# Attention over eight heads: a second buffer of turned probabilities, and the products with values moved behind the next head's context scores

### What is the reference?

```python
def mla_attend(q_nope, q_rope, ckv, k_rope, w_uk, w_uv, w_o):
    b, nk, _ = ckv.shape
    k_nope = (ckv @ w_uk).reshape(b, nk, MLA_H, D_NOPE)      # MLA_H 8, D_NOPE 128
    v = (ckv @ w_uv).reshape(b, nk, MLA_H, D_V)              # D_V 128
    s = (jnp.einsum('bqhd,bkhd->bhqk', q_nope, k_nope)
         + jnp.einsum('bqhr,bkr->bhqk', q_rope, k_rope)).astype(jnp.float32) * MLA_SCALE
    p = jax.nn.softmax(s, axis=-1).astype(v.dtype)
    o = jnp.einsum('bhqk,bkhd->bqhd', p, v)
    return o.reshape(b, -1, MLA_H * D_V) @ w_o

# in the layer:
op = mla_attend(qn_p, qr_p, ckv_p, kr_p, mla_w_uk[j], mla_w_uv[j], mla_w_o[j])   # 128 queries, 128 keys
...
os_ = mla_attend(qn_s, qr_s, ckv_all, kr_all, mla_w_uk[j], mla_w_uv[j], mla_w_o[j])  # 512 queries, 640 keys
```

### What does the change do?

There are two buffers of turned latent probabilities, used by turns from head to head; the first lies where `sq`, `root` and `rstd` lie, which the items do not use. ScalarE's copy of a head's first turn waits for the products of the head before the last one, no longer for those of the last one. TensorE's products of head h - 1 stand behind scores(5h + 4) and ahead of turn(5h + 3), and no longer behind turn(5h). VectorE's `take_values` of head h - 1 stands behind maximum(5h + 5), and no longer behind maximum(5h + 2). The last head's products and `take_values` stay at the end.

```diff
-        pt_lat = place("pt_lat", [P, 5, LAT])
+        pt_lat = [place("pt_lat0", [P, 5, LAT], at=sq_at), place("pt_lat1", [P, 5, LAT])]
...
                     for i, kt in enumerate((0, 1, 2, 3, 5)):
-                        pe.matmul(pm[:, 0:LAT], vk[:, kt, h * P:(h + 1) * P], pt_lat[:, i, :],
+                        pe.matmul(pm[:, 0:LAT], vk[:, kt, h * P:(h + 1) * P], pt_lat[h % 2][:, i, :],
                                   start=(i == 0), stop=(i == 4))
...
                 for n in range(n_items):
                     if n + 1 < n_items:
                         scores(n + 1)
+                    if n % 5 == 3 and n > 5:
+                        values(n // 5 - 1)
                     turn(n)
-                    if n % 5 == 0 and n:
-                        values(n // 5 - 1)
                 values(MH - 1)
...
-                    if q == 0 and h:
-                        act.wait_ge(pv_done, h)
-                    act.activation(pt_lat[:, 0:4, q * P:(q + 1) * P], st[:, 0, :].rearrange("p (k n) -> p k n", k=4),
+                    if q == 0 and h > 1:
+                        act.wait_ge(pv_done, h - 1)
+                    act.activation(pt_lat[h % 2][:, 0:4, q * P:(q + 1) * P], st[:, 0, :].rearrange("p (k n) -> p k n", k=4),
                                    ACT.Copy)
-                    act.activation(pt_lat[:, 4, q * P:(q + 1) * P], st[:, 1, 0:P], ACT.Copy).then_inc(turned_copied, 1)
+                    act.activation(pt_lat[h % 2][:, 4, q * P:(q + 1) * P], st[:, 1, 0:P], ACT.Copy).then_inc(turned_copied, 1)
...
                     if n + 1 < n_items:
                         maximum(n + 1)
-                    if n % 5 == 1 and n > 5:
+                    if n % 5 == 4 and n > 5:
                         take_values(n // 5 - 1)
```

### What does the profiler show before the change?

How to read it: one execution, slowest core, us unless ns; L and a number is a source line. 1 busy time by engine, 2 the same in 40 slices (tenths; PEclk the granted TensorE clock), 3 DMA queues, 4 the chain that set the end, 5 groups by cost and what they waited for, 6 DMA issues and landing times.

```text
span 3873.3 us, 67086 instructions
## 1 busy us (share of the span) xinstructions
PE 3490.6 (90%) x24914; PEld 3232.6 (83%) x24914; DVE 2095.7 (54%) x3521; ACT 1322.9 (34%) x2244; POOL 1294.9 (33%) x577
## 2 busy tenths in 40 slices
PE   4899999999999988983699999999998698999998
PEld 2689999898899977962588888889997576789997
DVE  8553674564356558388676766435654554341113
ACT  2253224414422254374233322442224223443223
POOL 0255334545533344302300000553335210454334
PEclk9999999999999999976799999999999799999999
DMA  6434554433454433466121110345443210343223
GB/s 222 137 120 148 189 195 142 120 92 115 131 179 169 149 110 117 134 207 206 51 60 53 54 58 27 123 131 177 166 151 117 63 36 1 93 126 97 74 73 116
DMA packets 173378, 457.72 MB, mean 118 GB/s; under 512 B 56784, under 2 KB 66448, under 8 KB 172432
## 3 DMA queue, kind: packets, MB, share of 16 engines
q1 hardware_dynamic: 145408, 438.46, 35.5%
q10 hardware_dynamic: 27792, 16.83, 1.4%
HBM read 416.79 MB, written 38.44 MB: 118 GB/s over the span
## 4 chain that ended last, share of the span: by engine, by line
issue 73%; POOL 15%; PE 6%; POOLq 2%; DMA 1%; ACT 1%; DVE 1%; DVEq 0%; ACTq 0%; SPq 0%
POOL ws L687 15%; PE banks L760 2%; PE banks L781 1%; PE banks L765 1%; POOLq L723 1%; POOLq L718 1%; PE banks L791 1%; POOLq L695 0%; PE banks L985 0%; PE banks L1015 0%; DMA inv_a<-blk_d 0%; PE banks L1038 0%; DMA wr<-in_w_slabs 0%; POOLq L686 0%; DMA l<-in_l 0%
## 5 line engine op out<-in xcount | busy, mean ns | idle before, releaser
L687 POOL TENSOR_TENSOR ws<-wr,ws 128x1024 fp32r<-128x1024 f32 x509 | 1239.5, 2436 | 2405.6 <-ACT ws L1453 2404.9
L1453 ACT ACTIVATE ws<-wr 128x1024 fp32r<-128x1024 f32 x509 | 538.0, 1057 | 1117.2 <-PE banks L765 441.4
L760 PE MATMUL banks<-hs,ws 128*128 128x320 f32 x3712 | 564.3, 309 | 0.4 <-DVE hs L2496 0.3
L760 PEld LDWEIGHTS banks<-hs,ws 128*128 128x128 f32 x3712 | 549.3, 188 | 1.2 <-DVE hs L2496 0.9
L781 PE MATMUL banks<-hs,ws 128*128 128x320 f32 (+2 forms) x2624 | 443.2, 320 | 58.6 <-DVE hs L2141 19.6
L781 PEld LDWEIGHTS banks<-hs,ws 128*128 128x128 f32 x2624 | 404.0, 194 | 87.4 <-issue 31.7
L781 PE MATMUL banks<-fs,ws 128*128 128x320 f32 x2304 | 374.1, 314 | 20.0 <-DVE acc L2862 11.3
L781 PEld LDWEIGHTS banks<-fs,ws 128*128 128x128 f32 x2304 | 347.2, 190 | 37.8 <-issue 13.8
L2294 DVE SCALAR_TENSOR_TENSOR mjunk<-mr,banks 128x1024 f32<-128x1024 f32 x284 | 335.6, 1219 | 73.6 <-DMA mr<-in_m_slabs 48.5
L760 PE MATMUL banks<-fs,ws 128*128 128x320 f32 x2304 | 351.7, 310 | 0.0
L760 PEld LDWEIGHTS banks<-fs,ws 128*128 128x128 f32 x2304 | 342.3, 189 | 2.4 <-issue 2.4
(11 more groups left out here) (308 smaller groups left out, 4528.1 us busy)
## 6 DMA issues: line engine op xcount, KB each, us to landing
wr<-in_w_slabs SPq DMA_DIRECT2D x509, 512.0 KB, 3.6
mr<-in_m_slabs SPq DMA_DIRECT2D x167, 512.0 KB, 5.0
ar_d<-ar SPq DMA_DIRECT2D x16, 640.0 KB, 4.0
bk_d<-bt SPq DMA_DIRECT2D x16, 640.0 KB, 5.2
ar<-ar_d SPq DMA_DIRECT2D x16, 640.0 KB, 4.2
bk<-bk_d SPq DMA_DIRECT2D x16, 640.0 KB, 5.4
mx<-in_m_slabs SPq DMA_DIRECT2D x16, 512.0 KB, 6.6
rkv<-rkv_d SPq DMA_DIRECT2D x24, 320.0 KB, 4.8
```

The source lines that it names most:

```text
L687: pool.tensor_tensor(ws[s % 2][:, 1, :], wr[:, s % 2, :], ws[s % 2][:, 0, :].bitcast(F32), ALU.subtract).then_inc(lo_ready, 1)
L760: pe.matmul(pu[:, t % 2, h, 0:HT], ws[s % 2][:, 0, k * P:(k + 1) * P], src[:, k, part, h * HT:(h + 1) * HT], start=(k + part == 0), stop=F ...
L1453: act.activation(ws[s % 2][:, 0, :], wr[:, s % 2, :], ACT.Copy).then_inc(hi_ready, 1)
```

### How long did it take before?

| | before |
|---|---|
| median of three runs | 3873.62 us |
| profiled execution, time | 3875.15 us |
| profiled execution, span | 3873.3 us |
| TensorE matmul busy | 3490.6 us (90%) |
| VectorE busy | 2095.7 us (54%) |
| ScalarE busy | 1322.9 us (34%) |
| GpSimd busy | 1294.9 us (33%) |
| mean granted TensorE clock | 0.957 |

### What happened to the run time?

About level: a run takes 0.37% less time than it did.

The kernel takes 3857.59 us after the change and 3873.02 us before it (medians of 20 runs each). The ratio is 0.9963, with a 95% interval of 0.9955 to 0.9972: a gain of 14.3 us by the ratio (3873.02 x 0.0037), between 10.8 and 17.4 us. Single runs of the one kernel lie up to 19 us apart.

What follows compares the result with a forecast made beforehand. TensorE was taken to bound the attention: 13.0 us of waits saved less 4.3 us given back nets 8.7 us, and with one clock loss gone 10 us in all, giving 3863.8 us, range 3860.0 to 3868.5 us.

Steps and rivals of the forecast that it cites:

- TensorE bounds the attention: In the attention, TensorE is busy nearly throughout each head, idle only while a turn waits for VectorE's division.
- both waits: Ahead of each head's third and fourth turns: TensorE's waits of 0.55 and 1.31 us go, seven times, 13.0 us.
- the first wait: Ahead of the third turn: 0.55 us, only because the value copy stands between that item's maximum and its division.
- the wait there: Ahead of the next head's first turn: the moved copy lengthens 0.27 us to about 1.0 us, six times.
- the sum: Over the attention's heads: 13.0 us of waits saved, 4.3 us given back at next heads' first turns.
- The net of the order: In the attention: TensorE's waits saved less the longer wait at next heads' first turns, 8.7 us.
- the clock's term: At the longest wait, ahead of the fourth turn: two heads' clock falls, about 1.7 us each; one loss goes.
- The way to the other side: At the new 1.0 us wait: clock falls every head, output product starts slow; six times 1.7 us return, about 3876 us.

### Why the direction and the path were right and the size was wrong

The main cause: with a head's products placed in front of the fourth turn and the value copy moved out of the third turn's way, TensorE no longer stands idle 0.55 and 1.31 us ahead of the third and the fourth turn in each of seven heads, and with the longer gap gone its clock no longer falls in the attention. The first part, less a new wait in six heads, is worth 9.3 us and the second 4.3 us, together the 13.7 us by which the stretch from the first turn to the output product got shorter (160.2 to 146.6 us). With eight useless transposes in each gap of 1.31 us of the old order the stretch took 155.9 us, which parts the two, and the whole kernel got 0.15% faster (interval 0.02 to 0.28%).

- That TensorE bounds the attention, and that its waits for VectorE's division are what can be gained: right. With the second buffer alone, ScalarE's 24.8 us of waits for the products went and the kernel took 3875.32 us, ratio 1.0004 (0.9994 to 1.0013).
- That both waits, 1.86 us a head, would go seven times, 13.0 us: right with the products behind the context scores. For the first wait it was said that it comes only from the value copy between maximum and division. With that copy moved and the products left, the 0.55 us did go, but the 1.31 us became 1.56 us, so the copy's move alone was worth 0.30 of the 0.55 us; with the copy's new wait a head took 20.33 us against 19.99, and the kernel 3872.82 us (ratio 0.9995, 0.9986 to 1.0005). The products' move is needed for the full 1.86 us.
- That the copy, now behind the maximum of the next head's first item, makes the wait there about 1.0 us in place of 0.27: right, 0.98 us. With the copy placed beneath the scores of that item instead, the wait was 0.27 us again and the stretch took 142.3 us in place of 146.6, so 4.3 us were given back, as the sum had it.
- The net of the order was put at 8.7 us and measured 9.3 us. A head got 1.24 us shorter (19.99 to 18.75) where the waits give 1.15 (1.86 - 0.71); the 0.09 us beside them, about seven times, are in no wait that the profile names.
- **The step that failed is the clock's term.** The prediction took two falls as seen, at 1.7 us each, and expected one of the two losses to go: 10 us in all, which leaves 1.3 us for it beside the 8.7 us of the waits (8.7 + 1.7 would be 10.4). Three falls were in that trace. The third was overlooked: it lay in the last products (6.06 us against 4.56), with a granted clock of 0.74 from 3310 to 3316 us. They cost 1.4, 1.4 and 1.5 us, and all three went, so a term of 4.3 us was counted as 1.3 us. The change took away the gap that the falls stood behind in every head but the first, and in the trace after it no fall was left, where the prediction took off a share. Three falls are also not rare for the old order: the kernel with only the second buffer had three as well, one of them long, and its stretch took 163.7 us; the kernel with only the value copy moved had two.
- The way to the other side, a clock that falls at the new wait of about 1 us in every head: it did not happen. Six such waits of 0.98 us in the trace after the change, no fall.
- The range, 3860.0 to 3868.5 us around 3863.8 us, was too narrow for this. Of the 6.2 us between 3863.8 and the measured 3857.59 us, 3.7 us are the clock's term and the net of the order (13.7 in place of 10 us). With them the forecast would have been 3859.9 us (3873.62 - 13.7), just below the range. The other 2.5 us are no step of the prediction: the median before came out 0.6 us lower (3873.02 in place of 3873.62), the forecast stands 0.2 us above its own sum, and the 15.4 us between the medians are 1.7 us more than the 13.7 us of single traces, which is within the interval of the ratio (10.8 to 17.4 us).

That the gap causes the fall rests on counts. In the three traces with a wait of 1.3 to 1.6 us ahead of the fourth turn (the kernel before, the second buffer alone, the copy moved alone) that turn was slow in 6 of 21 heads (the first head of each left out), and the last products were slow in all three. In the three traces where the gap is filled or covered (transposes in it, the change, the change with an earlier copy) it is 0 of 21 and none, though the waits of 0.95 and 0.37 us ahead of the last products are there as in the kernel before. The Trainium skill, TensorE: Matmul & The Clock Gate, section "A second HAM failure mode: psum-queue depth-cycling", tells of a kernel in which TensorE idles briefly and often between groups of matmuls, and whose clock for that swings between its two levels; these counts agree. The mean granted clocks of whole runs point the same way, though weakly: 0.9570 over 25 runs of the kernel before and 0.9561 over 10 runs with only the second buffer, against 0.9576 over 10 runs with the transposes in the gap and 0.9579 over 20 runs of the change, where single runs of one kernel differ by more (0.954 to 0.959 before). Why one head's gap brings a fall and the next one's doesn't stays open, and so does how many falls an average execution of the old order has: one trace was taken of each kernel.

### What carries over to other kernels?

When one engine bounds a pipeline and waits a little in each round, look for a block of its own work that depends on nothing in the round, and place it in front of the wait that comes last; a buffer that only frees another engine is worth nothing until the order uses it. Price the short waits of TensorE twice, once as idle time and once by the matmuls right behind them that run longer than their like, and count those over the whole stretch, its end too. Then ask where the displaced small work (here a copy of 1.84 us on VectorE) lands: beneath a block of the bounding engine it is free, between a maximum and its division it gave back 4.3 of 13.0 us.

### What did the runs show of the hardware?

- Gaps of only 1.3 to 1.6 us on TensorE, in a stretch in which it was otherwise nearly always busy, were followed in some heads by a granted clock at 1.2 in place of 2.4 GHz: five transposes took 1.33 us in place of 0.77, the granted clock was 0.57 over the 3.4 us from 3224.8 us, and the loss was 1.4 us a time in the kernel before. In the kernel with the second buffer alone one fall lasted from the turn at 3206.69 to about 3216 us at a granted clock of 0.50, and that head took 24.1 us (3192.74 to 3216.85) in place of 19.99.
- Added work made the kernel faster: 64 transposes of which nothing is used, 8.7 us of matmul time (8 x 1.09), brought the attention from 160.2 to 155.9 us in the traces, and the kernel to a ratio of 0.9985 (0.9972 to 0.9998).
- In the first head a wait of 1.56 us ahead of the fourth turn was followed by no fall in the five traces that kept it. Such a gap is no sufficient cause by itself.
